# The first norm's modulation: three chunks on TensorE with the weights stationary, four row tiles on VectorE

## The chip, the cores and the metric

The kernel runs on one core of one Trainium2 chip. Its time is the device time in microseconds (us), the median of some runs; lower is better. Engines are named as in the profile: PE is TensorE's matmuls, PEld its weight loads, DVE VectorE, ACT ScalarE, POOL GpSimd, SP SyncE, whose queue issues most transfers. A row such as "L984 PE MATMUL" names the line of the kernel's code that made the instruction.

## The reference

The reference runs two blocks of two layers each over 512 tokens of width 1024 (the first block has 256 context tokens as well). What matters here is the start of the first layer of the first block:

```python
shift, scale, gate = jnp.split(jax.nn.silu(c) @ w_mod + b_mod, 3, axis=-1)
shift_c, scale_c, gate_c = jnp.split(jax.nn.silu(c_ctx) @ w_mod + b_mod, 3, axis=-1)
h = rms_norm(x, norm_g) * (1 + scale[:, None]) + shift[:, None]
hc = rms_norm(ctx, norm_g) * (1 + scale_c) + shift_c
...
p = h @ w_in
```

The vectors c and c_ctx (1024 each) are multiplied with w_mod (1024x3072). Of its 24 column blocks of 128, blocks 0 to 7 give the shift, 8 to 15 the scale and 16 to 23 the gate. The first norm needs shift and scale, 16 blocks for two vectors. Everything else of the model (attention, a Fourier and a pooling mixer, retention, a gated recurrence, two feed-forward stages) follows and depends on h. All inputs are fp32.

## The kernel before

Activations lie with the features on the 128 partitions: xT has 8 rows (q, features 128q to 128q+127) of 768 columns (512 tokens and 256 context tokens). Weights come as tiles of 128 output columns, 512 KB each. ScalarE rounds a tile to a high part (L560), GpSimd or VectorE forms the low part (L570 or L580), and PE multiplies three combinations of high and low parts of weights and h. Each engine has a program of its own, written out by hand in a fixed order, and semaphores couple them. An engine takes its instructions strictly in that order, so what stands behind a waiting instruction waits too.

Before the first weight product the kernel does this:

- SyncE (start_sync, L2030) issues, in order: the tokens in two halves (3 MB), the small columns, the lambda vectors, the two condition vectors (c and c_ctx spread over all partitions), row tiles 0 and 1, the table of constants ("squares", with the identity and the ones), chunk 0, row tiles 2 and 3, chunk 1, row tiles 4 to 7, and weight tiles 0 and 1. A row tile is one transposed column block of w_mod, 128x1024 (512 KB); a chunk is four column blocks untransposed, 1024x512 (2 MB).
- ScalarE (start_scalar, L2103) squares the 8 rows of xT, then applies Silu to the conditions in both layouts. VectorE (start_vector, L2125) adds the squares up.
- PE (norm_tensor, L979) sums the squares over the partitions with six fp32 matmuls, 128x128 weights and one moving column (L984). ScalarE and VectorE make the inverse roots, and PE spreads them with six transposes (L1003).
- PE (first_mod_tensor, L2069) multiplies chunks 0 and 1 (blocks 0 to 3 of shift and of scale): the two condition columns are the weights and 512 columns of w_mod move, 8 matmuls a chunk (L2076). The 2x512 results are copied by ScalarE (start_later_scalar, which also rounds weight tiles 0 and 1 between) and turned by 16 small matmuls on PE (L2083).
- VectorE (sum_start_rows, L2152) makes the other 8 blocks from the row tiles, listed in MOD_SUMS: each is multiplied with both condition rows and summed, two products a tile (L2161). Its program waits for all of them before it goes on.
- Then first_rows_vector (L1037) makes h row by row: scale(q) multiplies xT with gain and inverse root (L1050), ScalarE adds the shift and rounds to h_hi (L1080), rest(q) forms h_lo (L1058). scale(0) and scale(4) are preceded by first_mod_vector for their half, which adds the bias and forms the gain (L2096, L2193). The order on VectorE is scale 0, scale 1, rest 0, scale 2, then scale q, rest q-2 for q from 3 to 7, rest 6, rest 7.
- PE (first_tensor, L1241) waits for each row's h_lo and multiplies weight tiles 0 and 1, the second four rows behind the first (L597). Six instructions make up a row of a tile: three with 512 columns and three with 256. From the third weight tile on, PE goes on with L624.

## Time and profile before

| | |
|---|---|
| median of 3 runs | 2150.32 us (2150.0 to 2151.08) |
| the profiled execution | 2152.45 us |
| its span, first to last instruction | 2151.0 us |
| PE busy | 2055.7 us, 96% |
| DVE busy | 1367.5 us, 64% |
| ACT busy | 875.8 us, 41% |
| POOL busy | 128.9 us, 6% |
| mean granted clock of PE | 0.98 |
| transferred | 238.28 MB, 111 GB/s on average, 299 GB/s in the first 54 us |

The span is one profiled execution; the time reported for it includes 1.4 us around it. A busy share is an average over stages with different limits, so an edit in one stage is read in that stage's own stretch of the trace. "PEclk" is the granted share of TensorE's full clock of 2.4 GHz; 0.50 is 1.2 GHz. Matmuls are pipelined: of a run of n of one kind, the spacing is found from the run's length less one instruction, over n-1.

### The profile page before, as it was taken

To read this page: it belongs to the slowest core of one execution; us is meant where nothing else is said; L and a number is where in the kernel's file an instruction comes from. 1 tells how busy PE (TensorE), PEld (TensorE's weight loads), DVE (VectorE), ACT (ScalarE), POOL (GpSimd) and SP (SyncE) were. 2 spreads that over 40 slices of the span, in tenths; PEclk is the share of its full clock that TensorE was granted. 3 is DMA by queue.
4 is the path that set the end of the run, shared out by engine and by line. 5 is a ranking of instruction groups with operands and counts; after the bars stand their busy time and mean duration, and the time that the engine had idled before them with its cause. 6 is when DMAs were issued, how large, how long until landed. Compare 5 with 4: busy or idle time off the path is not lost.

```text
span 2151.0 us, 26210 instructions
## 1 busy us (share of the span) xinstructions
PE 2055.7 (96%) x10350; PEld 1711.5 (80%) x10350; DVE 1367.5 (64%) x1928; ACT 875.8 (41%) x1363; POOL 128.9 (6%) x160
## 2 busy tenths in 40 slices
PE   4999999989999898999999999999999999999998
PEld 1888888867787777888888888888888888888886
DVE  7667767675666776775477635656795367644554
ACT  3357665224667524223354212336313355322221
POOL 1000000121000022000000000000000000000000
PEclk8999999989999998999999999999999999999999
DMA  8312212224222355443235444533544234433332
GB/s 299 113 59 69 67 62 69 81 67 148 73 75 74 88 147 172 138 127 89 69 98 168 143 110 137 156 109 91 173 134 121 69 93 137 134 107 89 98 97 80
DMA packets 312809, 238.28 MB, mean 111 GB/s; under 512 B 7024, under 2 KB 290032, under 8 KB 312048
## 3 DMA queue, kind: packets, MB, share of 16 engines
q1 hardware_dynamic: 293536, 166.87, 26.3%
q0 software_dynamic: 18432, 67.12, 10.1%
q10 hardware_dynamic: 720, 2.62, 0.4%
q8 instruction: 83, 1.36, 0.3%
q14 instruction: 38, 0.31, 0.0%
HBM read 234.49 MB, written 2.10 MB: 110 GB/s over the span
## 4 chain that ended last, share of the span: by engine, by line
PE 82%; DVE 7%; ACT 4%; issue 3%; DMA 2%; SPq 1%; POOL 0%; DVEq 0%; ACTq 0%; POOLq 0%
PE ps L624 63%; PE ps L597 3%; PE ps L2399 2%; PE ps L1422 1%; PE ps L1403 1%; ACT a_p L1687 1%; PE ps L1404 1%; DMA mod_w_out<-in_ada_w_turned 1%; PE ps L1433 1%; PE ps L2380 1%; DMA start_mod_rows<-in_w_mod_turned 1%; PE ps L1344 1%; PE ps L2466 1%; PE ps L1293 1%; DVE w_lo_second L580 1%
## 5 line engine op out<-in xcount | busy, mean ns | idle before, releaser
L624 PE MATMUL ps<-h_second_hi,w_hi_second 128*128 128x512 f32 x1120 | 449.1, 401 | 1.9 <-ACT w_hi_second L560 1.9
L624 PE MATMUL ps<-h_second_lo,w_hi_second 128*128 128x512 f32 x1120 | 438.9, 392 | 0.0
L624 PE MATMUL ps<-h_second_hi,w_lo_second 128*128 128x512 f32 x1120 | 277.1, 389 | 0.4 <-DVE w_lo_second L580 0.4
L580 DVE TENSOR_TENSOR w_lo_second<-w_raw_second,w_hi_second 128x1024 fp32r<-128x1024 f32 x160 | 196.7, 1230 | 97.0 <-ACT w_hi_second L560 97.0
L624 PEld LDWEIGHTS ps<-h_second_hi,w_hi_second 128*128 128x128 f32 x1120 | 211.8, 189 | 47.5 <-ACT w_hi_second L560 2.7
L624 PEld LDWEIGHTS ps<-h_second_lo,w_hi_second 128*128 128x128 f32 x1120 | 211.8, 189 | 44.2 <-issue 1.9
L624 PEld LDWEIGHTS ps<-h_second_hi,w_lo_second 128*128 128x128 f32 x1120 | 210.2, 188 | 45.2 <-DVE w_lo_second L580 0.8
L624 PE MATMUL ps<-h_hi,w_hi_first 128*128 128x512 f32 (+1 forms) x592 | 208.0, 365 | 3.0 <-ACT proj L1552 1.7
L624 PE MATMUL ps<-h_lo,w_hi_first 128*128 128x512 f32 (+1 forms) x592 | 201.3, 353 | 0.0
L560 ACT ACTIVATE w_hi_second<-w_raw_second 128x1024 fp32r<-128x1024 f32 x168 | 176.0, 1049 | 42.2 <-PE ps L624 33.2
L2784 ACT ACTIVATE conv<-ps,cols 128x512 f32<-128x512 f32 x44 | 34.4, 781 | 252.3 <-PE ps L624 250.0
L624 PE MATMUL ps<-act_hi,w_hi_down 128*128 128x512 f32 x352 | 136.9, 389 | 0.0
L624 PE MATMUL ps<-act_lo,w_hi_down 128*128 128x512 f32 x352 | 136.9, 389 | 0.0
L624 PE MATMUL ps<-h_hi,w_lo_first 128*128 128x512 f32 (+1 forms) x592 | 134.9, 360 | 0.0
L2294 DVE SCALAR_TENSOR_TENSOR xT<-ps,mod,xT 128x512 f32<-128x512 f32 x48 | 36.0, 751 | 151.2 <-PE ps L624 151.2
L624 PEld LDWEIGHTS ps<-h_hi,w_hi_first 128*128 128x128 f32 x592 | 112.9, 191 | 19.2 <-issue 6.5
L624 PEld LDWEIGHTS ps<-h_lo,w_hi_first 128*128 128x128 f32 x592 | 112.9, 191 | 15.7 <-issue 3.1
L624 PEld LDWEIGHTS ps<-h_hi,w_lo_first 128*128 128x128 f32 x592 | 96.6, 193 | 14.4 <-issue 2.4
L560 ACT ACTIVATE w_hi_down<-w_raw_down 128x1408 fp32r<-128x1408 f32 x32 | 44.1, 1380 | 145.7 <-PE ps L624 140.5
L2808 DVE SCALAR_TENSOR_TENSOR conv<-ps,cols,conv 128x511 f32<-128x511 f32 x44 | 33.0, 750 | 110.2 <-ACT conv L2784 110.2
L560 ACT ACTIVATE w_hi_first<-w_raw_first 128x1024 fp32r<-128x1024 f32 x64 | 67.8, 1059 | 86.2 <-PE ps L624 56.8
L924 DVE CUSTOM_DVE_ANT_0 mod_products_in<-mod_w_in,conditions,cols 128x1024 bf16<-128x1024 f32 x57 | 73.1, 1283 | 33.4 <-DMA mod_w_in<-in_w_mod_turned 32.5
(330 smaller groups left out, 3691.1 us busy)
## 6 DMA issues: line engine op xcount, KB each, us to landing
w_raw_second<-in_w_in SPq DMA_DIRECT2D x64, 512.0 KB, 4.6
w_raw_first<-in_w_in SPq DMA_DIRECT2D x48, 512.0 KB, 3.8
mod_w_mixer<-in_ada_w_turned POOLq DMA_DIRECT2D x47, 512.0 KB, 4.0
w_raw_second<-in_w_gate SPq DMA_DIRECT2D x44, 512.0 KB, 4.0
w_raw_second<-in_w_val SPq DMA_DIRECT2D x44, 512.0 KB, 4.7
w_raw_down<-in_w_down SPq DMA_DIRECT2D x32, 704.0 KB, 4.6
mod_w_ffn<-in_ada_w_turned POOLq DMA_DIRECT2D x32, 512.0 KB, 4.0
mod_w_in<-in_w_mod_turned POOLq DMA_DIRECT2D x27, 512.0 KB, 3.8
```

What stands on the lines that cost most here:

```text
L560: k.nc.scalar.activation(hi, raw, ACT.Copy).then_inc(k.sem.weight_rounded, 1)
L580: k.nc.vector.tensor_tensor(lo, raw, hi.bitcast(F32), ALU.subtract).then_inc(k.sem.weight_split_v, 1)
L597: last = tensor.matmul(k.ps[:, bank, 0:count], w[:, cut], x[q][:, first:first + count], start=(q == 0 and n == 0), stop=(q == t.k - 1 and ...
L624: last = tensor.matmul(k.ps[:, bank, 0:count], w[:, q * P:(q + 1) * P], rows[q][:, first:first + count], start=(n == 1), stop=(n == 3 * t.k))
L924: vector.tensor_tensor_reduce(out=products[:, :], in0=w[c.buffer][:, :], in1=conditions[:, v, :], scale=1.0, scalar=bias, op0=ALU.mult, op ...
L1293: last = tensor.matmul(k.ps[:, (2, 5, 6, 3)[s - 11], 0:FX], k.f_tok[:, q, g, :], k.dft_x[:, c, q, :], start=(q == 0), stop=(q == 3))
L1344: last = tensor.matmul(k.ps[:, 7, 2 * c:2 * c + 2], k.head_sq[j][:, c * P:(c + 1) * P], k.ones_half[:, 0:P:QK], start=True, stop=True)
L1403: tensor.matmul(out, k.a_q[m][:, cut], k.a_khi[m][:, keys], start=True, stop=False)
L2294: vector.scalar_tensor_tensor(x, k.ps[:, t.parts[0][0], :], k.modulation(l, gate + t.n), x, ALU.mult, ALU.add).then_inc(k.sem.evacuated_v, 1)
L2399: last = tensor.matmul(k.banks(bank, 1024)[:, c * QK:(c + 1) * QK], k.key[:, cut], right_half(k.g_q[:, cut], half), start=True, stop=True)
L2784: scalar.activation(k.conv[:, :], product, ACT.Identity, bias=k.column("conv_b_2", 22 * l + half * FFH + i), scale=k.column("conv_w_2", 66 ...
L2808: settle_vector(k, vector.scalar_tensor_tensor(k.conv[:, 1:TX], product[:, 0:TX - 1], tap(1), k.conv[:, 1:TX], ALU.mult, ALU.add))
```

## The change

TensorE now forms three chunks, in the order shift 0 to 3, scale 0 to 3, shift 4 to 7, and VectorE only the four row tiles of scale 4 to 7. For the chunks the roles of the operands are swapped: a 128x128 block of w_mod is the stationary operand, the two condition columns move, and the result lies with the features on the partitions, so the copy by ScalarE and the turning matmuls are gone. Each chunk is 4 blocks of 8 matmuls, and a block's end is signalled. PE's program begins with start_tensor: chunk 0, the sums of squares, half of chunk 1, the transposes of the roots, the other half, chunk 2; only then first_tensor. VectorE waits for 8 block products ahead of the first half's gain and for all 12 ahead of the second's. Transfers are issued in the order of use: columns, tokens, chunk 0, conditions, row tiles 0 and 1, constants, chunk 1, row tiles 2 and 3, chunk 2, weight tiles 0 and 1, then the lambda vectors and the rest. ScalarE applies Silu to the condition columns first of all and rounds weight tiles 0 and 1 inside first_rows_scalar, ahead of rows 1 and 2. The lambda dot products on VectorE move behind the first norm's rows. Some buffers change places for it. The core of the diff:

```diff
@@ constants
-MOD_ORDER = (0, 2)
-MOD_SLOTS = 2
-MOD_SUMS = (4, 12, 5, 13, 6, 14, 7, 15)
+MOD_ORDER = (0, 2, 1)
+MOD_SLOTS = 3
+MOD_BLOCKS = MOD_COLS // P
+MOD_SUMS = (12, 13, 14, 15)
...
@@ first_rows_scalar
     norm_root(k, 0, TA)
-    start_later_scalar(k)
     for q in range(KT):
+        if q in (1, 2):
+            round_tile(k, q - 1)
...
@@ start_sync
+    sync.dma_start(k.cols[:, :], dram["columns"]).then_inc(s.columns_landed, 16)
     for half in (0, 1):
...
-    sync.dma_start(k.cols[:, :], dram["columns"]).then_inc(s.columns_landed, 16)
-    sync.dma_start(k.lamv[:, :, :, :].rearrange("p l a k -> p (l a k)"),
...
+    load_first_chunk(k, 0)
     for v in (0, 1):
         load_condition(k, 0, v, v)
     load_start_rows(k, 0)
     load_start_rows(k, 1)
     sync.dma_start(k.squares[:, :, :], dram["squares"]).then_inc(s.consts_landed, 16)
-    load_first_chunk(k, 0)
+    load_first_chunk(k, 1)
     load_start_rows(k, 2)
     load_start_rows(k, 3)
-    load_first_chunk(k, 1)
-    for m in range(4, len(MOD_SUMS)):
-        load_start_rows(k, m)
+    load_first_chunk(k, 2)
     for u in (0, 1):
         load_tile(k, u)
+    sync.dma_start(k.lamv[:, :, :, :].rearrange("p l a k -> p (l a k)"),
...
-    sync.wait_ge(s.start_summed, 2)
...
-def first_mod_tensor(k):
-
-    s, tensor, per = k.sem, k.nc.tensor, MOD_COLS // P
+def start_tensor(k):
+
+    s, tensor = k.sem, k.nc.tensor
     tensor.wait_ge(s.conditions_ready, 1)
-    for j in (0, 1):
-        tensor.wait_ge(k.first_mod_landed[j], 16)
+    first_mod_tensor(k, 0, range(MOD_BLOCKS))
+    tensor.wait_ge(s.consts_landed, 16)
+    tensor.wait_ge(s.squares_summed, 1)
+    for q in range(6):
+        last = tensor.matmul(norm_sums(k, 0)[0][:, q:q + 1], k.ssq[:, q * P:(q + 1) * P], k.ones[:, 0:1], start=True,
+                             stop=True)
+    last.then_inc(s.norm_summed, 1)
+    first_mod_tensor(k, 1, range(2))
+    tensor.wait_ge(s.norm_inverted, 1)
+    for q in range(6):
+        over = k.roots[:, q:q + 1].broadcast_to([P, P])
+        last = tensor.transpose(spread_roots(k, TA)[:, q * P:(q + 1) * P], over, k.ident)
+    last.then_inc(s.norm_spread, 1)
+    first_mod_tensor(k, 1, range(2, MOD_BLOCKS))
+    first_mod_tensor(k, 2, range(MOD_BLOCKS))
+
+def first_mod_sums(k, j):
+    return k.ps[:, (3, 7, 2)[j], 0:2 * MOD_BLOCKS]
+
+def first_mod_tensor(k, j, blocks):
+
+    s, tensor = k.sem, k.nc.tensor
+    tensor.wait_ge(k.first_mod_landed[j], 16)
+    for b in blocks:
         for q in range(KT):
-            last = tensor.matmul(k.ps[0:2, 2 + j, :], k.act_c[:, q:2 * KT:KT], k.mod_chunks[j][:, q, :],
+            last = tensor.matmul(first_mod_sums(k, j)[:, 2 * b:2 * b + 2], k.mod_chunks[j][:, q, b * P:(b + 1) * P], k.act_c[:, q:2 * KT:KT],
                                  start=(q == 0), stop=(q == KT - 1))
         last.then_inc(s.first_mod_product, 1)
-    for j in (0, 1):
-        tensor.wait_ge(s.first_mod_copied, j + 1)
-        for q in range(per):
-            at = 2 * (j * per + q)
-            last = tensor.matmul(k.ps[:, 7, at:at + 2], k.first_mod_rows[j][0:2, q * P:(q + 1) * P],
-                                 k.ident[0:2, 0:2], start=True, stop=True)
-        last.then_inc(s.first_mod_turned, 1)
...
 def first_mod_vector(k, half):
     s, vector = k.sem, k.nc.vector
-    if half == 0:
-        vector.wait_ge(s.first_mod_turned, 2)
+    for j in ((0, 1), (2,))[half]:
+        vector.wait_ge(s.first_mod_product, MOD_BLOCKS * (j + 1))
+        first = MOD_BLOCKS * MOD_ORDER[j]
         for v in (0, 1):
-            for which in (0, 1):
-                column = 8 * which + v
-                last = vector.tensor_tensor(k.mod1[:, 0, v, 8 * which:8 * which + 4], k.ps[:, 7, column:column + 8:2],
-                                            k.column("b_mod", 8 * which, 4), ALU.add)
-        settle_vector(k, last)
+            last = vector.tensor_tensor(k.mod1[:, 0, v, first:first + 4], first_mod_sums(k, j)[:, v::2],
+                                        k.column("b_mod", first, 4), ALU.add)
+    settle_vector(k, last)
     first_norm_gain(k, 0, 4 * half, 4)
     vector.wait_ge(s.norm_gain_ready, 2 * half + 2)
...
@@ start_scalar
+    scalar.wait_ge(s.columns_landed, 16)
+    scalar.activation(k.act_c[:, :], k.column("c", 0, 16), ACT.Silu).then_inc(s.conditions_ready, 1)
     for q in range(KT):
...
-    scalar.wait_ge(s.columns_landed, 16)
-    scalar.activation(k.act_c[:, :], k.column("c", 0, 16), ACT.Silu).then_inc(s.conditions_ready, 1)
     silu_conditions(k, 0, 0, (0, 1))
...
-def start_later_scalar(k):
...
@@ start_vector
-    vector.wait_ge(s.lam_landed, 16)
-    settle_vector(k, vector.tensor_tensor(k.lam_products[:, :, :, :], k.lamv[:, :, 0:4:2, :], k.lamv[:, :, 1:4:2, :],
...
     sum_start_rows(k, 0)
+    sum_start_rows(k, 1)
     norm_invert(k, 0, TA)
-    for m in range(1, len(MOD_SUMS)):
-        sum_start_rows(k, m)
+    sum_start_rows(k, 2)
+    sum_start_rows(k, 3)
     vector.wait_ge(s.start_summed, 2 * len(MOD_SUMS))
...
@@ tensor_program
-    k.nc.tensor.wait_ge(k.sem.consts_landed, 16)
+    start_tensor(k)
     for l in range(2):
-        norm_tensor(k, l, TA)
-        if l == 0:
-            first_mod_tensor(k)
+        if l:
+            norm_tensor(k, l, TA)
...
@@ vector_program
             first_rows_vector(k)
+            lam_dots_vector(k)
             bounds_vector(k)
             lam_vector(k)
```

## Rows read from the trace of the kernel before

**Rows 1.** The page: the chain that ended last, shares by engine.

```profile
PE 82%; DVE 7%; ACT 4%; issue 3%; DMA 2%; SPq 1%; POOL 0%; DVEq 0%; ACTq 0%; POOLq 0%
```

**Rows 2.** Chain of work, 0 to 110 us: start, us, what.

```profile
17.04 16.60 DMA start_mod_rows<-in_w_mod_turned
...
33.76 1.28 DVE mod_products_in L2161
...
40.68 3.25 DVE mod_products_in L2161
...
62.57 13.00 PE ps L597 x72
```

**Rows 3.** Timeline, 0 to 45 us: start, us, engine, line, operation.

```profile
16.91 0.42 DVE L2140 TENSOR_REDUCE small<-lam_products 128x4 f32<-128x256 f32 x1
...
19.02 2.72 PE L984 MATMUL ps<-squares,summed_squares 128*128 128x1 f32 x12 [19.02 <-DMA squares<-in_squares]
...
22.33 1.54 PE L1003 MATMUL ps<-squares,inverse_roots 128*128 128x128 f32 x6 [0.58 <-DVE inverse_roots L1021]
...
24.53 16.10 PE L2076 MATMUL ps<-first_mod,act_c 128*2 128x512 f32 x32 [0.66 <-DMA first_mod<-in_w_mod_first]
...
39.35 1.06 ACT L560 ACTIVATE w_hi_first<-w_raw_first 128x1024 fp32r<-128x1024 f32 x1 [4.97 <-DMA w_raw_first<-in_w_in]
...
40.49 5.65 POOL L570 TENSOR_TENSOR w_lo_first<-w_raw_first,w_hi_first 128x1024 fp32r<-128x1024 f32 x2 [40.04 <-ACT w_hi_first L560]
```

**Rows 4.** Timeline, 44 to 72 us, same columns.

```profile
49.27 2.19 DVE L1050 SCALAR_TENSOR_TENSOR norm_tmp<-xT,norm_gain,ps 128x512 f32<-128x512 f32 x4
...
55.59 0.23 DVE L2193 SCALAR_TENSOR_TENSOR norm_gain<-mod,cols 128x4 f32<-128x4 f32 x2
...
55.73 0.79 PE L597 MATMUL ps<-h_hi,w_hi_first 128*128 128x512 f32 x1 [0.81 <-DVE h_lo L1058]
...
55.85 1.14 DVE L1050 SCALAR_TENSOR_TENSOR norm_tmp<-xT,norm_gain,ps 128x512 f32<-128x512 f32 x2
...
61.38 1.14 DVE L1058 SCALAR_TENSOR_TENSOR h_lo<-norm_tmp,mod,h_hi 128x512 fp32r<-128x512 f32 x2
...
70.42 1.06 ACT L560 ACTIVATE w_hi_first<-w_raw_first 128x1024 fp32r<-128x1024 f32 x1 [2.97 <-PE ps L597]
```

**Rows 5.** Timeline of PE, around 120 and 1036 us.

```profile
120.01 1.40 PE L1344 MATMUL ps<-squares,head_sq 128*128 128x2 f32 x12
...
1035.56 1.84 PE L2466 MATMUL ps<-squares,head_square 128*128 128x1 f32 x16
1037.26 1.03 PE L2466 MATMUL ps<-squares,g_near_scores 128*128 128x1 f32 x8
```

**Rows 6.** Windows of chosen stretches: us, PE busy (instructions), PEclk, DMA, GB/s.

```profile
896.50:900.00 3.50, 3.50 (x33) 1.00 0.23 28
1035.60:1038.10 2.50, 2.50 (x25) 1.00 0.00 0
...
1039.40:1042.70 3.30, 3.30 (x10) 0.50 0.56 159
```

**Rows 7.** Windows: PE, PEld, DVE, ACT, POOL busy (instructions), PEclk, DMA, GB/s.

```profile
0.00:5.00 5.00, 0.00 (x0) 0.00 (x0) 0.76 (x2) 1.28 (x1) 0.20 (x4) 1.00 0.69 229
5.00:10.00 5.00, 0.00 (x0) 0.00 (x0) 1.92 (x2) 2.42 (x3) 0.00 (x0) 1.00 0.96 405
10.00:15.00 5.00, 0.00 (x0) 0.00 (x0) 4.50 (x5) 4.05 (x5) 0.00 (x0) 1.00 0.94 326
15.00:20.00 5.00, 0.98 (x5) 0.98 (x5) 3.62 (x10) 4.94 (x7) 0.00 (x0) 1.00 1.03 410
...
25.00:30.00 5.00, 5.00 (x8) 0.81 (x7) 3.98 (x7) 0.00 (x0) 0.00 (x0) 1.00 1.03 389
30.00:35.00 5.00, 5.00 (x13) 1.02 (x12) 2.44 (x4) 0.59 (x1) 0.00 (x0) 1.00 1.04 403
...
55.00:60.00 5.00, 4.18 (x12) 3.25 (x12) 4.93 (x12) 2.62 (x5) 0.00 (x0) 0.53 0.00 0
```

More of the change, by code:

```diff
@@ L260, in place_first @@
         self.h_lo = self.place("h_lo", [P, KT, TA], F32R)
-        self.lamv = self.place("lamv", [P, 2, 4, QK], at=low + 8192)
-        self.lam_products = self.place("lam_products", [P, 2, 2, QK], at=low + 12288)
-        self.first_mod_rows = [self.place(f"first_mod_rows{b}", [P, MOD_COLS], at=low + 14336 + 2048 * b)
-                               for b in (0, 1)]
         raw = self.top
@@ L288, in place_first @@
         self.a_pt = self.place("a_pt", [P, TA // P, P])
-        places = (raw + 8192, *(room + 4 * MOD_SLOTS * KT * MOD_COLS + 4096 * b for b in range(5)),
-                  scratch + 6 * 3072, scratch + 6 * 3072 + 4096)
+        places = (scratch + 3 * 3072, scratch + 3 * 3072 + 4096, scratch + 6 * 3072, scratch + 6 * 3072 + 4096)
         self.start_rows = [self.place(f"start_mod_rows{m}", [P, D], at=at) for m, at in enumerate(places)]
@@ L298, in place_first @@
         self.f_tok = self.place("f_tok", [P, TA // P, 2, P], at=scratch + 20480)
+        self.lam_products = self.place("lam_products", [P, 2, 2, QK], at=self.top)
         self.head_sq = [self.place(f"head_sq{j}", [P, TA]) for j in (0, 1)]
@@ L302, in place_first @@
         self.a_qz = self.place("a_query_padded", [P, 2, 2, P], F32R, at=self.top)
+        self.lamv = self.place("lamv", [P, 2, 4, QK], at=self.top)
         self.f_cw = self.place("f_cw", [P, 2, 2, P])
@@ L985, in norm_tensor @@
     tensor.wait_ge(s.squares_summed, 4 if call == 6 else call + 1)
-    if call == 0:
-        for q in range(6):
-            last = add(q, k.ssq, True, True)
-    else:
-        square = k.square if call == 1 else k.square2
-        for q in range(4):
-            add(q, k.ssq, True, False)
-        tensor.wait_ge(s.last_squared, 3 if call == 6 else call)
-        for q in range(4):
-            last = add(q, square, False, True)
-        for q in range(4, t // P):
-            add(q, k.ssq, True, False)
-            last = add(q, square, False, True)
+    square = k.square if call == 1 else k.square2
+    for q in range(4):
+        add(q, k.ssq, True, False)
+    tensor.wait_ge(s.last_squared, 3 if call == 6 else call)
+    for q in range(4):
+        last = add(q, square, False, True)
+    for q in range(4, t // P):
+        add(q, k.ssq, True, False)
+        last = add(q, square, False, True)
     last.then_inc(s.norm_summed, 1)
@@ L2109, in start_scalar @@
         scalar.activation(k.head_sq[q % 2][:, :], k.xT[:, q, :], ACT.Square).then_inc(s.start_squared, 1)
-    scalar.wait_ge(s.columns_landed, 16)
-    scalar.activation(k.act_c[:, :], k.column("c", 0, 16), ACT.Silu).then_inc(s.conditions_ready, 1)
     silu_conditions(k, 0, 0, (0, 1))
     scalar.wait_ge(s.eps_set, 1)
-def start_later_scalar(k):
-    s, scalar = k.sem, k.nc.scalar
-    for j in (0, 1):
-        scalar.wait_ge(s.first_mod_product, j + 1)
-        scalar.activation(k.first_mod_rows[j][0:2, :], k.ps[0:2, 2 + j, :], ACT.Copy).then_inc(s.first_mod_copied, 1)
-        round_tile(k, j)
 def start_vector(k):
@@ L2136, in start_vector @@
     vector.tensor_copy(k.small[:, 61:62], k.eps[:, :]).then_inc(s.squares_summed, 1)
-    vector.wait_ge(s.lam_landed, 16)
-    settle_vector(k, vector.tensor_tensor(k.lam_products[:, :, :, :], k.lamv[:, :, 0:4:2, :], k.lamv[:, :, 1:4:2, :],
-                                          ALU.mult))
-    vector.tensor_reduce(k.small[:, 2:6], k.lam_products[:, :, :, :].rearrange("p l a k -> p (l a) k"), AX, ALU.add).then_inc(
-        s.lam_dots, 1)
     vector.wait_ge(s.columns_landed, 16)
@@ L2163, in sum_start_rows, with lam_dots_vector @@
                                     accum_out=k.mod1[:, 0, v, n:n + 1]).then_inc(s.start_summed, 1)
+def lam_dots_vector(k):
+    s, vector = k.sem, k.nc.vector
+    vector.wait_ge(s.lam_landed, 16)
+    settle_vector(k, vector.tensor_tensor(k.lam_products[:, :, :, :], k.lamv[:, :, 0:4:2, :], k.lamv[:, :, 1:4:2, :],
+                                          ALU.mult))
+    vector.tensor_reduce(k.small[:, 2:6], k.lam_products[:, :, :, :].rearrange("p l a k -> p (l a) k"), AX, ALU.add).then_inc(
+        s.lam_dots, 1)
 def lam_scalar(k):
```

15 lines of the change are left out of this document (7 added, 8 removed).

## The prediction

> **What bounds the kernel now.** I read the page first: TensorE (PE) is busy 96% of the span (the table above) and carries 82% of the chain that ended last [rows 1]. So a microsecond won or lost before PE's dense part begins shows in the end time, and nothing later hands it back. Then I read the chain over the first 110 us [rows 2]. Up to 33.6 us it runs through the issue and the transfers of the row tiles that VectorE (DVE) multiplies, then through DVE's products. One of the last takes 3.25 us, most others 1.28, while GpSimd (POOL) splits the first two weight tiles beside it [rows 2, 3]. At 49.27 us DVE scales the first norm's first row [rows 4] and from 62.57 us PE holds the chain [rows 2]. PE itself is not on the chain before that: its modulation products, 16.1 us for two chunks, end at 40.6 us [rows 3], and it waits ten microseconds for h.
>
> The first norm's rows run on DVE at about 2.2 us a row. The gain of the later four rows is made at 55.59 us, row 4 is scaled from 55.85, and its h_lo, which comes three scales and three rests later, ends at 62.5. Then 72 matmuls take 13.0 us without a gap [rows 2, 4]. That is the anchor: **PE's dense part starts 6.7 us after row 4 is scaled**, because the order on DVE between the two is fixed.
>
> **What goes.** Four row tiles leave DVE (eight products of some 1.3 us), and with them the wait for the last row tile. The two copies on ScalarE and PE's 16 small transposes go too. All this lies on the present chain. The bytes stay the same: four tiles of 512 KB go and a chunk of 2 MB comes.
>
> **What comes on PE.** Each of three chunks needs four blocks of eight matmuls with 128x128 weights in fp32 and two moving columns: 96 in all. The six sums of squares, the same shape with one moving column, show twelve records [rows 3], so an fp32 matmul is two records, and the change brings 192 pairs of weight load and matmul where 32 stood. Their price is that of those twelve: 2.72 us, less the 0.35 of one record, over 11 steps is 0.214 us a record. Elsewhere the same shape costs half: eight with one column in 1.03 us, less 0.25, over 7 steps is 0.111, and twelve with two columns take 1.40 us in all [rows 5, 6]. Those run at a granted clock of 1.00, that is 2.4 GHz. In the first 29 us the rows read 1.00 too, but PE gets through 8 records of the first chunk from 25 to 30 us and 13 of the same from 30 to 35 [rows 7]; I go by the spacing and take the start, the twelve sums with it, as 1.2 GHz. So everything hangs on which level these 192 get.
>
> The trace shows a case near this one. From 1035.56 to 1038.15 us PE does nothing but 24 such records with one column, without a pause, then dense matmuls of 512 columns, and at 1039.4 the granted clock is 0.50 [rows 5, 6]. PE was busy in every slice of that stretch. So a run of these matmuls did not hold the high level, although PE was never idle, and a run some 45 us long that starts from the low level should not reach it. Against this stands one row: 32 records with 64 moving columns at the same spacing run at 1.00 all through [rows 6]. Two columns are nearer to one than to 64, so I take **0.214 us**, and keep 0.111 as the other end.
>
> The Trainium skill says otherwise. Its page "TensorE: Matmul & The Clock Gate", in the table "Why this matters for your kernels", advises to keep TensorE busy without a break to get its full clock, and its section "LDWEIGHTS (loading the stationary operand)" prices a load by its columns alone, an estimated 107 ns for 128. By that page of the Trainium skill the 192 would cost an estimated 20.5 us. By the row at the start they cost 41. The first rule is a rival below; the trace disagrees with it where PE was busy with one-column matmuls and the clock still fell.
>
> **When PE can start.** Bytes moved by 5, 10 and 15 us are 1.15, 3.17 and 4.80 MB [rows 7]. Chunk 0 now stands after the columns and the tokens, so 5.46 MB must have landed: 15 us plus 0.66 MB at 410 GB/s is 16.6. The table of constants, 6.12 MB down the present queue, is reached at 18.2 by the same count and released PE at 19.02 [rows 3, 7], so 0.8 comes on top: 17.4. The lambda vectors, which slow the stretch from 10 to 15 us, now stand behind; I take 17.2, between 16.6 and 18.
>
> **PE's new sequence**, from 17.2: chunk 0 (64 x 0.214 = 13.7) to 30.9; twelve records of the sums, 2.6, to 33.5; half of chunk 1, 6.85, to 40.35; six transposes of the roots, 1.3 by their row [rows 3], to 41.65; the other half to 48.5; chunk 2, 13.7, to 62.2, with the last record's end 62.4. Chunk 1 (10.05 MB) lands by 29 and chunk 2 (13.2 MB) by 37.5 at the same 400 GB/s, the roots are inverted by 34: PE waits for nothing. It is itself the longest thing in the start.
>
> **What DVE makes of it.** Its four row tiles cost 10.6 us and it stands at the norm_spread wait from 40 on. Chunks 0 and 1 are there at 48.8, four adds and two gains end at 49.4, and row 0 is scaled within 0.2 us of the 49.27 of before [rows 4]. So nothing is won there: the wait for eight block products replaces the DVE products one for one. Rows 0 to 3 run as before to 55.6. Then DVE waits for product 12, which sits in the middle of its queue: behind it are row 4's scale, but also the h_lo of rows 2 and 3, finished work that PE could use. It comes at 62.5; two adds (0.2) and the gains with their wait (0.3) and row 4 is scaled at 63.05, against 55.85: **+7.2 us**. PE starts the first weight tiles only after its 192 records, at 62.4. The six records of a row of one weight tile took some 2 us at the low clock (12 in 4.18 us [rows 7], the first at 55.73 [rows 4]) and take 1.08 at the high one (72 in 13.0), so rows 0 and 1 run low to 66.3, rows 2 and 3 are released at 65.4 and 67.6, and at 69.8 row 4 starts; the clock rose at 59.7 before (mean 0.53 from 55 to 60) [rows 7] with PE at such work from 52.7, and should be up by then. From there it is the same 13.0 us: +7.2 again. If the clock came up later than row 4, each low row costs 0.9 more, some 3 us at worst.
>
> **Edits at nothing.** ScalarE rounds weight tiles 0 and 1 between its first rows (1.06 us each); they landed at 39.3 [rows 3], and rest of row 1 has 1 us to spare; if not, DVE's wait for product 12 hides up to 7 us of it. POOL's two splits (5.65 us together [rows 3]) now fall beside DVE's rows 1 to 4; what they stretched before was 2 us on a product, some 4 on two [rows 2], and the same 7 us of waiting hide that. The lambda dots move behind the rows: two operations of 0.42 us (the second in [rows 3]) and their waits, about 1.1, on a DVE that has nothing on the chain until 80 us, and ScalarE, which needs them, next rounds at 70.42 after waiting for PE 2.97 us [rows 4]. With that cover gone it would be 1 us. Silu of the columns ahead of the squares: 0.2 us and at most a table load beside the token transfer. The SyncE queue has the same transfers in another order and loses one wait that nothing needs. The tokens land about 0.6 us later behind the columns; the sums have 15 us of slack.
>
> **The sum.** The removed 13 us of DVE time are replaced by PE's chain, equal for the first half and 7.2 us longer for the second. The profiled execution took 2152.45 us with a span of 2151.0; I expect a span of 2158.2, 2159.65 for that execution. The median of the runs is 2150.32, so **2157.5 us**. Bounds: a start between 16.6 and 18 gives -0.6 to +0.8, spacing 0.21 to 0.218 gives -0.9 to +0.9, a late rise of the clock up to +3.
>
> **Rivals.**
> A, full clock. PE, busy without a break from 17.2, gets 2.4 GHz after some 20 records, as the products of 512 columns did. Then chunk 0 ends at 26.5, the sums at 27.9, half of chunk 1, landed at 29, at 32.5, all of it with the transposes at 36.8, chunk 2, landed at 37, at 44.1. DVE's rows of weights end at 35.7, row 0 is scaled at 37.8, row 4 at 44.7: 11.2 us earlier, less up to some 4 for POOL's splits, which then do hit: 2139.1 to 2143. It decides from the point where the clock goes up before 25 us. For it speaks the 64-column row, against it the one-column rows. It is what the rule of the Trainium skill cited above, "TensorE: Matmul & The Clock Gate", comes to here.
> B, the clock comes up on the way, by the 128-column transposes at 41.65. Second half of chunk 1 ends at 45.2, chunk 2 at 52.3; row 4 is scaled at 53, 2.9 us early: 2147.4, not to be told from no change.
> C, slower by more: besides the low clock through the 192, the rise comes after 69.8 or chunk 0 lands at 18 or later: 2159 to 2161.5.
>
> **Chances.** Forecast with C 0.86 (C 0.12 of it), A 0.08, B 0.06. About 0.2%, 4.3 us, is what a measurement can tell from no change. The range must reach 8 in 10: 2154.0 to 2161.5 takes the forecast and C with their bounds. Slower 0.86, same 0.06, faster 0.08.
>
> **What would show it.** Right: after 17 us PE's records at the modulation line 0.213 apart and some 0.35 us long each, with no halving of the spacing before 62; DVE idle about 7 us before the adds of the second half; h_lo of row 4 at about 69.8. Wrong: records 0.11 apart, or PE waiting for a chunk, or DVE with no wait for PE.

## The result, and the profile after

| | before | after |
|---|---|---|
| median | 2149.98 us (12 runs, 2147.02 to 2152.53) | 2154.41 us (12 runs, 2152.93 to 2158.36) |
| the profiled execution | 2152.45 us | 2156.44 us |
| its span | 2151.0 us | 2155.0 us |

The ratio is 1.0023 with an interval of 1.0015 to 1.0032: the change makes the kernel slower by 4.9 us, 3.2 to 6.9. That lies inside the range and on the forecast side, 3.1 us under the forecast of 2157.5.

From the page of after, the shares of the chain that ended last by engine, for [rows 1]:

```profile
PE 84%; DVE 6%; ACT 4%; issue 3%; DMA 2%; POOL 0%; SPq 0%; DVEq 0%; ACTq 0%; POOLq 0%
```

PE carries 84% of the chain, where it had 82%. The chain of work of after over the first 110 us (start, us, what) says where the two points come from; it answers to [rows 2]:

```profile
2.10 14.75 DMA first_mod<-in_w_mod_first
...
16.99 13.78 PE ps L2090 x64
30.77 2.56 PE ps L2067 x12
33.33 6.83 PE ps L2090 x32
40.16 1.38 PE ps L2074 x6
41.54 20.29 PE ps L2090 x96
...
69.10 13.00 PE ps L593 x72
```

One transfer, then nothing but PE from 16.99 to 61.83 us: the modulation products hold the whole start. The 72 matmuls that began at 62.57 [rows 2] begin at 69.10, 6.5 us later, and take the same 13.00 us. The timeline of after, 17 to 77 us (start, us, engine, line, operation), answers to [rows 3] and [rows 4]:

```profile
16.99 13.78 PE L2090 MATMUL ps<-act_c,first_mod 128*128 128x2 f32 x64 [16.99 <-DMA first_mod<-in_w_mod_first]
...
48.73 2.19 DVE L1042 SCALAR_TENSOR_TENSOR norm_tmp<-xT,norm_gain,ps 128x512 f32<-128x512 f32 x4
...
51.66 5.31 POOL L566 TENSOR_TENSOR w_lo_first<-w_raw_first,w_hi_first 128x1024 fp32r<-128x1024 f32 x2 [51.22 <-ACT w_hi_first L556]
...
53.99 3.26 DVE L1050 SCALAR_TENSOR_TENSOR h_lo<-norm_tmp,mod,h_hi 128x512 fp32r<-128x512 f32 x2
...
61.85 0.23 DVE L2102 TENSOR_TENSOR mod<-ps,cols 128x4 f32<-128x4 f32 x2 [4.59 <-PE ps L2090]
...
62.11 0.23 DVE L2195 SCALAR_TENSOR_TENSOR norm_gain<-mod,cols 128x4 f32<-128x4 f32 x2
...
62.38 1.14 DVE L1042 SCALAR_TENSOR_TENSOR norm_tmp<-xT,norm_gain,ps 128x512 f32<-128x512 f32 x2
...
76.95 1.06 ACT L556 ACTIVATE w_hi_first<-w_raw_first 128x1024 fp32r<-128x1024 f32 x1 [2.18 <-PE ps L593]
```

Row 0 is scaled at 48.73, half a microsecond earlier than before; then DVE waits 4.59 us for PE, and row 4 is scaled at 62.38 instead of 55.85 [rows 4]. ScalarE's next rounding comes at 76.95 instead of 70.42, again 6.53 later. Windows of after (us, busy of PE, PEld, DVE, ACT and POOL, PEclk, DMA share, GB/s), for [rows 7]:

```profile
40.00:45.00 5.00, 5.00 (x25) 5.00 (x26) 0.23 (x2) 0.00 (x0) 0.00 (x0) 1.00 0.82 277
45.00:50.00 5.00, 5.00 (x25) 5.00 (x25) 1.74 (x7) 0.49 (x1) 0.00 (x0) 1.00 0.00 1
```

The transfers are over by 45 us, and PE gets through 25 records in five microseconds, as many as it did beside them from 22 to 27 us: 0.2 us each. So the price of a record does not come from the transfers. The PEclk column reads 1.00 here, as it does for the start of before, where I had read the low level from the spacing. Whether that reading is right is the first thing that the experiments had to show (e5).

### The profile page after: what moved, and what is told of

The parts are those of the page before. It is cut to its first block, busy times and chain, and to the rows that moved or that the text cites. A ratio compares the mean times of both kernels' runs of the same rounds, so it can differ in the third digit from the quotient of the medians.

```text
span 2155.0 us, 26474 instructions
## 1 busy us (share of the span) xinstructions
PE 2075.6 (96%) x10494; PEld 1746.5 (81%) x10494; DVE 1356.2 (63%) x1914; ACT 872.7 (40%) x1360; POOL 128.3 (6%) x160
## 4 chain that ended last, share of the span: by engine, by line
PE 84%; DVE 6%; ACT 4%; issue 3%; DMA 2%; POOL 0%; SPq 0%; DVEq 0%; ACTq 0%; POOLq 0%
PE ps L620 63%; PE ps L593 3%; PE ps L2401 2%; PE ps L2090 2%; PE ps L1415 1%; PE ps L1396 1%; ACT a_p L1680 1%; PE ps L1397 1%; DMA mod_w_out<-in_ada_w_turned 1%; PE ps L1426 1%; PE ps L2382 1%; PE ps L1337 1%; DMA first_mod<-in_w_mod_first 1%; PE ps L1286 1%; PE ps L2468 1%
```

## The experiments

Two questions. Why does a record cost 0.213 us and not 0.11: the clock's level, a fixed price of 128x128 weights with few moving columns, or the engine's not being busy enough? And how much of a delay at the start reaches the end: 6.5 went in and 4.9 came out. For each run I give the time at which row 4 is scaled in its profile, as its distance to the 55.85 of before, and the ratio of the times, turned into microseconds.

**e1: 64 moving columns.** The change, with the two condition columns repeated 32 times.

```diff
@@ first_mod_tensor
-            last = tensor.matmul(first_mod_sums(k, j)[:, 2 * b:2 * b + 2], k.mod_chunks[j][:, q, b * P:(b + 1) * P], k.act_c[:, q:2 * KT:KT],
+            n = 2 * MOD_COPIES
+            last = tensor.matmul(first_mod_sums(k, j)[:, n * b:n * (b + 1)].rearrange("p (o n) -> p o n", n=2),
+                                 k.mod_chunks[j][:, q, b * P:(b + 1) * P],
+                                 k.act_c[:, q:2 * KT:KT].rearrange("p (o n) -> p o n", o=1).broadcast_to([P, MOD_COPIES, 2]),
...
```

> The change, with the two condition columns repeated 32 times in the moving operand, so 64 columns move for each 128x128 weight load; the 192 records stay 192. Theory 1 (clock): the price of a record is that of the clock level, and two moving columns never bring the level up. With 64 it comes up some microseconds after 17 us, records then stand 0.11 us apart, chunk 2 waits for its landing at 37 us and ends at 44.1, row 4 is scaled at 44.7 and the time is 7 to 11 us under the kernel before, 2139 to 2143 us. Rival (fixed price): a 128x128 fp32 weight load at the start costs 0.213 us whatever the clock, for instance beside 400 GB/s of transfers; then nothing moves against the change, row 4 stays at 62.4 us and the time is some 5 us over the kernel before.

The timeline of PE in e1:

```profile
16.75 13.89 PE L2092 MATMUL ps<-act_c,first_mod 128*128 128x64 f32 x64 [16.75 <-DMA first_mod<-in_w_mod_first]
...
41.10 20.58 PE L2092 MATMUL ps<-act_c,first_mod 128*128 128x64 f32 x96
```

64 records take 13.89 us and 96 take 20.58, as with two columns: 0.213 apart to the end. Row 4 is scaled at 62.26, +6.4; the time is 2156.48 against 2150.46, ratio 1.0027 (1.0018 to 1.0036). 32 times the columns cost 0.1 us a chunk and brought nothing. I had expected them to raise the clock, since [rows 6] show 32 such records at the high level all through. That row showed a level that had been reached before and was kept; it didn't show that such records could reach it.

**e2: without the third chunk's matmuls.** DVE takes chunk 1's sums in their place.

```diff
@@ start_tensor
-    first_mod_tensor(k, 2, range(MOD_BLOCKS))
@@ first_mod_vector
-        vector.wait_ge(s.first_mod_product, MOD_BLOCKS * (j + 1))
+        vector.wait_ge(s.first_mod_product, MOD_BLOCKS * min(j + 1, 2))
...
```

> The change without the 64 records of chunk 2: the second half's gain takes chunk 1's sums in place of its own, so part of the computation is left out. Theory 1 with PE as the longest thing in the start: PE's modulation ends at 48 us, VectorE does not wait for the second half, PE's dense part starts 13.5 us earlier on PE's side and row 4 is scaled at 55.4 us plus what GpSimd's splits stretch on VectorE (one h_lo took 3.26 us in the trace of the change, 2.1 more than the others), so 55.4 to 58: about the kernel before, -0.5 to +2 us. Rival (the cost of the change lies elsewhere, in the new order of transfers, the lambda dots or the rounding moved into ScalarE's rows): the time stays 4 to 7 us over the kernel before.

Time 2150.14, ratio 1.0003 (0.9993 to 1.0012): with those 64 records gone, what is left is within the error of before. The timeline of e2 shows what is late next:

```profile
48.85 2.19 DVE L1042 SCALAR_TENSOR_TENSOR norm_tmp<-xT,norm_gain,ps 128x512 f32<-128x512 f32 x4
...
54.11 3.26 DVE L1050 SCALAR_TENSOR_TENSOR h_lo<-norm_tmp,mod,h_hi 128x512 fp32r<-128x512 f32 x2
...
57.82 1.14 DVE L1042 SCALAR_TENSOR_TENSOR norm_tmp<-xT,norm_gain,ps 128x512 f32<-128x512 f32 x2
```

Row 0 is where it is in after, row 4 at +2.0. Those two microseconds are DVE beside POOL: one row's rest, at 54.11, takes 3.26 us while POOL splits the weight tiles, and 1.14 otherwise. In after the wait for product 12 hides them. The version leaves out the sums of shift 4 to 7, so it is a measurement and not a kernel to use. The Trainium skill, page "SBUF — State Buffer", section "SBUF: two separate sides", says that a DVE instruction with two operands in SBUF and a GpSimd instruction lock a pair of ports against each other, and that the one that comes second waits for the whole of the other. The 3.26 us against 1.14 of this rest, whose operands lie in SBUF, agree with that; so does the scaling at 51.90 in after, which reads one operand from PSUM and takes its usual 2.19 us beside POOL.

**e3: the roles swapped, nothing else.** Before, with two chunks and eight row tiles, but the weights stationary, and without the copies and turns.

```diff
@@ first_mod_tensor
-        for q in range(KT):
-            last = tensor.matmul(k.ps[0:2, 2 + j, :], k.act_c[:, q:2 * KT:KT], k.mod_chunks[j][:, q, :],
-                                 start=(q == 0), stop=(q == KT - 1))
...
+        for b in range(per):
+            at = 2 * (j * per + b)
+            for q in range(KT):
+                last = tensor.matmul(k.ps[:, 7, at:at + 2], k.mod_chunks[j][:, q, b * P:(b + 1) * P],
+                                     k.act_c[:, q:2 * KT:KT], start=(q == 0), stop=(q == KT - 1))
...
```

> The kernel before with only the roles of the operands swapped for its two chunks: 128 records instead of 32 and the small turning matmuls and ScalarE's copies gone; order of transfers, row tiles and the rest as before. Theory 1: from 24.5 us the 128 records at 0.213 end at 51.9 us, past VectorE's 48.6, row 0 is scaled at 52.5 instead of 49.3: +3.2 us. Rival (full clock, records at 0.11 once PE is busy): PE ends at 39.5, VectorE's row tiles set the start as before, 0 us.

The timeline of e3:

```profile
24.68 27.44 PE L2078 MATMUL ps<-act_c,first_mod 128*128 128x2 f32 x128 [0.66 <-DMA first_mod<-in_w_mod_first]
...
52.25 0.37 DVE L2091 TENSOR_TENSOR mod<-ps,cols 128x4 f32<-128x4 f32 x4 [3.53 <-PE ps L2078]
```

The two chunks that took 16.1 us [rows 3] take 27.44, and DVE, which had waited for nothing of PE's here, waits 3.53 us. Row 4 is scaled at 59.52, +3.7. The start behaves as its arithmetic says. The time doesn't: 2150.37, ratio 1.0001 (0.9991 to 1.0011). That opened the second question, which the table below takes up.

**e4: three chunks with the old roles.** All of the change, its order of transfers and its split of the blocks, but the condition columns are the weights again, with ScalarE's copies and the turning matmuls.

```diff
@@ start_tensor
-    first_mod_tensor(k, 1, range(2))
+    first_mod_tensor(k, 1)
...
-    first_mod_tensor(k, 1, range(2, MOD_BLOCKS))
-    first_mod_tensor(k, 2, range(MOD_BLOCKS))
+    turn_first_mod(k, 0)
+    turn_first_mod(k, 1)
+    first_mod_tensor(k, 2)
+    turn_first_mod(k, 2)
@@ first_mod_tensor
+    for q in range(KT):
+        last = tensor.matmul(k.ps[0:2, first_mod_bank(j), :], k.act_c[:, q:2 * KT:KT], k.mod_chunks[j][:, q, :],
+                             start=(q == 0), stop=(q == KT - 1))
+    last.then_inc(s.first_mod_product, 1)
...
```

> The change with the roles of the operands as in the kernel before: three chunks on PE, 512 columns of w_mod moving over the two condition columns as weights, each followed by ScalarE's copy and four small turning matmuls; order of transfers, four row tiles and all else as in the change. Theory 1: 48 records; chunk 0 starts at 17, the clock comes up after about 4.5 us and chunk 0 ends at 26.2, chunk 1 (landed 29) at 36, chunk 2 (landed 37) at 45.3, its sums are turned at 47; row 0 is scaled at 39.3, row 4 at 47.8, with up to 2 us more for GpSimd's splits: 6 to 8 us under the kernel before, 2142 to 2144 us. Rival (a third chunk on PE is too much whichever operand moves): row 4 later than 55.8 us, no gain on the kernel before.

The timeline of PE and DVE in e4:

```profile
16.79 9.45 PE L2097 MATMUL ps<-first_mod,act_c 128*2 128x512 f32 x16 [16.79 <-DMA first_mod<-in_w_mod_first]
...
26.16 1.50 PE L2073 MATMUL ps<-squares,summed_squares 128*128 128x1 f32 x12
...
28.13 7.03 PE L2097 MATMUL ps<-first_mod,act_c 128*2 128x512 f32 x16 [0.46 <-DMA first_mod<-in_w_mod_first]
...
38.40 2.19 DVE L1044 SCALAR_TENSOR_TENSOR norm_tmp<-xT,norm_gain,ps 128x512 f32<-128x512 f32 x4
...
47.36 1.14 DVE L1044 SCALAR_TENSOR_TENSOR norm_tmp<-xT,norm_gain,ps 128x512 f32<-128x512 f32 x2
```

Windows of e4 for the first chunk, the sums and the second chunk:

```profile
16.80:21.60 4.80, 4.80 (x6) 0.71 (x7) 0.74 (x5) 2.37 (x3) 0.00 (x0) 1.00 1.01 408
22.00:26.00 4.00, 4.00 (x10) 0.68 (x8) 3.76 (x7) 0.72 (x2) 0.00 (x0) 1.00 1.04 393
26.20:27.60 1.40, 1.40 (x13) 1.38 (x12) 0.47 (x2) 0.00 (x0) 0.00 (x0) 1.00 1.06 395
```

Six records in the first 4.8 us, ten in the 4 us from 22 on: the spacing halves near 21.7 us, while the clock column reads 1.00 on both sides. From then on a chunk takes 7.03 us, and the twelve one-column records of the sums 1.50 instead of 2.70 us, beside transfers of the same 395 GB/s. So the sums too get half the price, with no change to their own code. Row 0 is scaled 10.9 us earlier than before, row 4 8.5 earlier. The time is **2139.72 us** against 2150.46, ratio 0.9949 (0.9937 to 0.9961), 11.0 us faster: this version beats both kernels. I had expected row 4 at 47.8, and 6 to 8 us.

**e5: a warm PE ahead of the two-column records.** The change, with eight idle matmuls of 512 columns on the tokens.

```diff
@@ start_tensor
+    tensor.wait_ge(s.x_landed0, 16)
+    for n in range(8):
+        tensor.matmul(k.ps[:, 0, :], k.xT[:, n % 4, 0:P], k.xT[:, n % 4, X_], start=True, stop=True)
```

> The change with eight idle fp32 matmuls of 512 columns (tokens times tokens, into an unused bank) on PE from the landing of the first tokens at 7.7 us, ahead of chunk 0. They add no work that the result needs and bring the clock up by about 13 us. Theory 1 (a run of two-column matmuls does not hold the high level, as the one-column run at 1036 us did not): the first records stand 0.11 apart, the clock falls within some microseconds, the rest stand 0.213 apart; at most 2 to 3 us are won, row 4 is scaled at 59.5 to 62.4 us and the time is 2 to 6 us over the kernel before. Rival (PE busy without a pause holds the clock, whatever it computes): records 0.11 apart through all 192, chunk 2 ends at 44, row 4 at 44.7 to 46, 8 to 11 us under the kernel before.

Windows of e5, the same columns:

```profile
8.10:12.00 3.90, 3.90 (x5) 1.70 (x6) 2.76 (x3) 3.25 (x4) 0.00 (x0) 1.00 0.98 403
12.00:16.90 4.90, 4.90 (x12) 1.90 (x10) 4.38 (x6) 3.38 (x4) 0.00 (x0) 1.00 1.05 401
...
17.00:22.00 5.00, 4.70 (x42) 4.72 (x42) 0.93 (x5) 2.24 (x3) 0.00 (x0) 0.98 1.01 406
22.00:26.00 4.00, 4.00 (x20) 4.00 (x21) 3.75 (x7) 1.25 (x2) 0.00 (x0) 0.50 1.05 393
26.00:30.00 4.00, 4.00 (x20) 4.00 (x20) 1.30 (x3) 0.27 (x1) 0.00 (x0) 0.50 1.03 396
...
50.00:55.00 5.00, 5.00 (x25) 5.00 (x25) 3.48 (x3) 1.80 (x4) 3.21 (x2) 0.50 0.01 3
```

The first two lines are the idle matmuls: 5 records in 3.9 us, then 12 in 4.9, so they bring the level up. Their weights are 128x128 as well; it is not the big weight loads alone that keep the clock down, and what differs is the 512 columns. The other lines decide the first question. The same records of the same line, beside the same transfers, go 42 in five microseconds while the granted clock reads 0.98, and 20 in four once it reads 0.50. Here the column itself gives the level: 0.2 us a record is 1.2 GHz, 0.11 is 2.4 GHz. And between 22 and 26 us PE and its weight loads are busy for all four microseconds, and the clock stays low, for over thirty more. Row 4 is at +2.8, at 58.62 where I had expected 59.5 at the earliest; time 2149.27, ratio 0.9993 (0.9983 to 1.0004).

The Trainium skill's advice that I had set against the forecast, to keep TensorE busy without a break ("TensorE: Matmul & The Clock Gate", "Why this matters for your kernels"), does not hold for these records: here they were busy without a break and lost the high level.

**e6: warm, and 64 columns.** e1's records, e5's idle matmuls, and three more ahead of chunk 1.

```diff
@@ start_tensor
+    tensor.wait_ge(s.x_landed0, 16)
+    for n in range(8):
+        tensor.matmul(k.ps[:, 0, :], k.xT[:, n % 4, 0:P], k.xT[:, n % 4, X_], start=True, stop=True)
...
+    for n in range(3):
+        tensor.matmul(k.ps[:, 0, :], k.xT[:, n % 4, 0:P], k.xT[:, n % 4, X_], start=True, stop=True)
     first_mod_tensor(k, 1, range(2))
```

> The 64-column version with the same eight idle matmuls ahead of chunk 0 and three more between the sums of squares and chunk 1, where PE would wait for chunk 1's landing. Theory 1b (64 columns hold the high level, as at 896 us, but do not bring it up from the low one): the granted clock is high before 17 us and stays, records 0.11 apart, chunk 0 ends at 24, chunk 1, landed at 28, at 36 with the transposes, chunk 2, landed at 37, at 44.1; row 0 is scaled at 37, row 4 at 45 to 46.5: 8 to 11 us under the kernel before. Rival (fixed price of a 128x128 fp32 load at the start, beside the transfers): records stay 0.213 apart whatever the clock, about 5 us over the kernel before.

The timeline of PE in e6, and under it its windows:

```profile
17.09 7.33 PE L2097 MATMUL ps<-act_c,first_mod 128*128 128x64 f32 x64 [0.45 <-DMA first_mod<-in_w_mod_first]
...
29.33 4.98 PE L2097 MATMUL ps<-act_c,first_mod 128*128 128x64 f32 x32 [0.93 <-DMA first_mod<-in_w_mod_first]
...
35.38 20.58 PE L2097 MATMUL ps<-act_c,first_mod 128*128 128x64 f32 x96
```

```profile
17.10:24.40 7.30, 7.30 (x66) 7.30 (x66) 3.00 (x9) 3.49 (x4) 0.00 (x0) 1.00 1.03 405
...
36.00:55.00 19.00, 19.00 (x91) 19.00 (x90) 9.35 (x20) 6.05 (x10) 5.32 (x2) 0.50 0.50 141
```

All of chunk 0 ran at the high level, 64 records in 7.33 us, where e5's two columns lost it in the middle of the same chunk. So in these two profiles 64 columns kept the level through the chunk and two did not. Then, after the one-column sums, three idle matmuls and 0.93 us of waiting for chunk 1, the clock fell at 31.7, 2.4 us into the next 64-column records, and it never came back under the 96 that followed. So 64 columns did not hold the level there either, and I had not expected that: row 4 was to be scaled by 46.5. Row 4 is scaled at 56.53, +0.7; time 2144.26 against 2149.85, ratio 0.9963 (0.9948 to 0.9979), 8.0 us faster (5.6 by the medians). That this lies in the 8 to 11 us I had expected is luck: the start stage that was to bring them ended where it does in before.

**e7 to e10: delays by themselves.** Before, with one DVE product (some 1.3 us) repeated 3, 5, 1 and 2 times ahead of the first norm. The edit of e7, with 5, 1 and 2 for the 3 in the others:

```diff
@@ start_vector
-    vector.wait_ge(s.start_summed, 2 * len(MOD_SUMS))
+    conditions, _, products = k.mod_places[0]
+    for e in range(3):
+        vector.wait_ge(s.start_summed, 2 * len(MOD_SUMS) + e)
+        vector.tensor_tensor_reduce(out=products[:, :], in0=k.start_rows[7][:, :], in1=conditions[:, 1, :], scale=1.0,
+                                    scalar=k.column("b_mod", 15), op0=ALU.mult, op1=ALU.add,
+                                    accum_out=k.mod1[:, 0, 1, 15:16]).then_inc(s.start_summed, 1)
+    vector.wait_ge(s.start_summed, 2 * len(MOD_SUMS) + 3)
```

> The kernel before with three more row-tile products on VectorE at the end of its start, repeats of the last one: a delay of 4.0 us ahead of the first norm's rows, nothing else. It asks how much of a delay of the start reaches the end, since three versions ended 1 to 3.5 us better than their start stage says. Theory a (all of it; the difference is chance in when the clock falls later): +4.0 us, interval over +2. Theory b (a later stage hides some 2 us, or PE's clock falls less often after a shift): +1 to +2.5 us.

> The same with five more products, 6.6 us: the delay that the change puts on row 4. Theory a: +6.6 us. Theory b: +4 to +5 us, as the change measured, and the difference to the version with three products again its own 2.6 us.

> The kernel before with one more product on VectorE at the end of its start: a delay of 1.3 us. Delays of 4.0 and 7.0 us in the profile measured +1.7 and +6.7 us at the end. Theory a (a start delay reaches the end whole and the difference is chance): +1.3 us. Theory c (where PE's later low-clock stretches fall depends on when the work after the start begins, so that a delay is worth its size plus or minus some 3 us): anything from -2 to +3, and the four delays together not on a line of slope one through zero.

> The same with two products, 2.7 us. Theory a: +2.7 us. Theory c: -1 to +5 us, off the line by more than its interval.

**e11: e4 with a delay.** e4 with four such products added, to see the same from the other side.

```diff
@@ start_vector
     vector.wait_ge(s.start_summed, 2 * len(MOD_SUMS))
+    for e in range(4):
+        vector.wait_ge(s.start_summed, 2 * len(MOD_SUMS) + e)
+        vector.tensor_tensor_reduce(out=products[:, :], in0=k.start_rows[3][:, :], in1=conditions[:, 1, :], scale=1.0,
...
+    vector.wait_ge(s.start_summed, 2 * len(MOD_SUMS) + 4)
```

> The version with three chunks in the old roles and four more products on VectorE, 5.3 us of work. In its profile VectorE waited 2.9 us for the turned sums ahead of row 0, scaled at 38.4; with the products row 0 is scaled at 40.8 and row 4 at 49.5 (2.1 us later). It is a second measurement of that version: 8.9 to 9.5 us under the kernel before if the first, 11.0 us under with 8.5 us in the start stage, stands; if VectorE were not what sets its rows now, the delay would cost nothing and 11 us would stay.

e8 came out as the theory of a whole delay has it (6.7 us for 6.6), though its interval reaches down to theory b. For e7 and e10 the interval takes in both theories, for e9 it lies below the 1.3 us of theory a. e11 ends 6.7 us under before (4.1 to 9.2) where I had expected 8.9 to 9.5; its row 4 is scaled at 50.01, half a microsecond late.

All runs together, sorted by the start. "Start" is the distance of row 4's scale to 55.85, from the profile; "end" is the ratio less one, times the median of before of the same runs:

| | start, us | end, us (interval) | end less start |
|---|---|---|---|
| e4 | -8.5 | -11.0 (-13.5 to -8.4) | -2.5 |
| e11 | -5.8 | -6.7 (-9.2 to -4.1) | -0.8 |
| e6 | +0.7 | -8.0 (-11.2 to -4.5) | -8.6 |
| e9 | +1.3 | -1.7 (-3.9 to +0.6) | -3.0 |
| e2 | +2.0 | +0.6 (-1.5 to +2.6) | -1.3 |
| e10 | +2.5 | +1.5 (-1.3 to +4.3) | -1.0 |
| e5 | +2.8 | -1.5 (-3.7 to +0.9) | -4.3 |
| e3 | +3.7 | +0.2 (-1.9 to +2.4) | -3.5 |
| e7 | +4.0 | +1.7 (-1.1 to +4.5) | -2.3 |
| e1 | +6.4 | +5.8 (+3.9 to +7.7) | -0.6 |
| after | +6.5 | +4.9 (+3.2 to +6.9) | -1.6 |
| e8 | +7.0 | +6.7 (+4.1 to +9.0) | -0.4 |

A delay of 1.3, 2.5 or 4.0 us alone can't be told from none, and 7.0 us comes through. In all twelve rows the end lies below the start, by 0.4 to 4.3 us and once by 8.6. For most of them the interval takes in the full start shift; for e3, e5, e6 and e9 it doesn't. The twelve are not independent: e1 to e4 share one set of runs of before, e5 to e8 another, e9 to e11 a third, and the 55.85 is the same profile throughout. That profile is no outlier in its start, since row 4 of e9, e10, e7 and e8 stands where their 1, 2, 3 and 5 products of 1.3 us put it, to 0.4 us.

Where those microseconds go can be seen in single profiles. The windows of before, over two stretches later in the program:

```profile
702.00:706.00 4.00, 3.44 (x25) 3.28 (x26) 3.02 (x5) 0.78 (x2) 0.53 (x1) 1.00 0.25 55
...
1698.10:1704.90 6.80, 6.80 (x22) 5.64 (x22) 0.87 (x1) 0.91 (x1) 0.00 (x0) 0.50 0.26 77
```

Windows of after, over the stretches that answer to these and to the one at 1039.4 in [rows 6], and one at 656 us:

```profile
656.50:662.50 6.00, 6.00 (x20) 4.73 (x19) 3.20 (x7) 4.23 (x9) 0.00 (x0) 0.50 0.00 0
711.20:714.40 3.20, 3.20 (x16) 3.10 (x15) 1.88 (x4) 0.28 (x1) 0.53 (x1) 0.50 0.34 109
1046.80:1050.20 3.40, 3.40 (x20) 2.87 (x19) 0.89 (x1) 0.93 (x1) 0.00 (x0) 1.00 0.32 82
1702.50:1709.30 6.80, 6.80 (x46) 6.08 (x44) 1.23 (x1) 2.83 (x3) 0.00 (x0) 1.00 0.19 55
```

The timeline of ScalarE, the same rounding behind the last stretch, in before and then in after:

```profile
1708.91 1.05 ACT L560 ACTIVATE w_hi_second<-w_raw_second 128x1024 fp32r<-128x1024 f32 x1
```

```profile
1713.34 1.05 ACT L556 ACTIVATE w_hi_second<-w_raw_second 128x1024 fp32r<-128x1024 f32 x1
```

ScalarE's roundings are the same 262 instructions in both kernels, so they show how late after is at each point. It is 6.4 to 6.7 us late from 77 to 617 us. Then its clock is low for 3.4 us longer than before's near 656, and the distance is 8.1; it falls for 3.4 us at 711, where before's stays high, and the distance is 9.7; it is 9.1 behind 815. At 1039 the clock of before falls for 3.4 us, with PE busy all through, and at 1698 for 6.8; that of after falls at neither place, and the distance is 7.6 and then 4.4. Between these places it stays where it is, nearly always to 0.15 us. So in these two profiles the code carries the start delay along whole, and what changes it, up or down, is where the low level comes and what work it meets. The profile of e9 has a fall of 3.4 us near 1700, and that of e11 has both, each for 3.4 us:

```profile
1033.60:1036.80 3.20, 3.20 (x12) 2.62 (x10) 0.00 (x0) 0.00 (x0) 0.00 (x0) 0.50 0.57 159
1692.30:1695.50 3.20, 3.20 (x9) 2.62 (x10) 0.47 (x1) 0.52 (x1) 0.00 (x0) 0.50 0.39 111
```

The other ten profiles have neither. Between 80 and 2120 us the profiles of before and after have the most low clock of all, 58 us each; the others have 41 to 55. An estimate for each profile, its start shift plus half of the difference in that low time, gives the difference of the profiled times to 1.1 us in ten of the twelve; it is 3.0 too low for e2 and 2.5 too high for after. Over the 28 runs of before beside e9 to e11 the mean granted clock goes from 0.984 to 0.980 as the time goes from 2144.3 to 2156.0 us. This also says where most of e6's 8.6 us are. Against before it is late by 0.7 us at 80 us, and early by 1.3 at 659, 4.0 at 1047 and 7.1 at 1709, with steps at the places where before's clock fell (near 650, 1039 and 1698) and e6's did not. Nor is it this execution alone: over e6's eight the mean granted clock is 0.983, against 0.982 in the 31 of before beside them, although the start of e6's profile has 27 us of recorded low clock and that of before 17. Why e6 falls less often later is not shown. **Open:** whether the start time itself steers these falls, which the column "end less start" hints at, all of one sign. It does not fix them: e1 and after start 0.1 us apart, and their profiles have 41 and 58 us of low clock. A profile is one execution, and one kernel's executions differ by 5 to 12 us among themselves, so whether a start of a given length gets fewer falls on average is not shown.

## Why the prediction was right, point by point

- **The price of a record**, "the value 0.214": right. 64 records in 13.78 us, less 0.35, over 63 steps is 0.213, and e5 shows with the clock column beside it that this is the low level. The reading of [rows 7] by its spacing, against a column of 1.00, was what the forecast hung on; e4, where the column reads 1.00 while the spacing halves, shows that it gives no level ahead of its first change in a profile.
- **"The trace shows a case near this one"**: right in what it concluded, lucky in the case. The fall at 1039.4 came 1.2 us behind the run of one-column records, under records of 512 columns, and it does not come in every execution. The timeline of after has the same run (the same 1.84 and 1.03 us), and the stretch behind it, from 1046.8, reads 1.00:

```profile
1044.69 1.84 PE L2468 MATMUL ps<-squares,head_square 128*128 128x1 f32 x16
1046.39 1.03 PE L2468 MATMUL ps<-squares,g_near_scores 128*128 128x1 f32 x8
```

  Eleven of the thirteen profiles have no fall there. So this run of 2.6 us did not show that such records lose the level. What shows it is e5, where the clock fell 4.5 us into two-column records that ran without a gap, and after, where it did not rise under them in 45 us.
- **"When PE can start"**, 17.2: it was 16.99, 0.2 early.
- **"PE's new sequence"**: sums from 30.63 (30.9), transposes from 40.02 (40.35), last product at 61.8 (62.4). No wait for a chunk anywhere.
- **"What DVE makes of it"**: 0.7 us too much. Row 0 was scaled at 48.73 (49.4) and row 4 at 62.38 (63.05), so the shift is 6.5 where the sum had 7.2. Of the 0.7, PE accounts for 0.6 (0.2 of its start, the rest of its sequence), and the adds and gains took 0.53 instead of 0.65. Row 4's h_lo, which has to come before PE's 72 matmuls, followed after the same 6.7 us, as the anchor had it.
- **"Edits at nothing"**: the POOL splits did stretch DVE's rests, by 2.1 us, and DVE's wait of 4.59 us for product 12 hid that; e2 takes the wait away and the two microseconds appear. The wait was 2.4 us shorter than the 7 that I had counted on, mostly by this stretch.
- **"A microsecond won or lost before PE's dense part begins shows in the end time, and nothing later hands it back"**: right of the code, too strong of the time. Up to 617 us after's delay stands unchanged, but each place where the clock is low in one execution and not in the other moves it, in after by 1.6 to 3.1 us. The forecast had no term for that. By the medians 4.4 of 6.5 us arrived, by the ratio 4.9, and its interval (3.2 to 6.9) takes in all 6.5, so for this change a loss behind the start is not shown; e3 and e9, whose intervals lie under their start shifts, make it likely that a delay can be lost. Of the 3.1 us by which the forecast was too high, 0.7 are the term above, 0.3 a median of before that came out lower over more runs, and 2.1 are this.
- **The rivals.** A, full clock, did not happen: two-column records neither raised the level (after) nor kept one that they were given (e5). By the spacing of PE's records the clock came up at 65.9, four microseconds into the dense part, so B (a rise on the way at the transposes) fell as well; it is also in time for row 4, so C has nothing in it.

What the change gives away is now plain. At one level both roles cost the same: a chunk is 16 records of 0.43 us or 64 of 0.11 at 2.4 GHz, about 7 us, and twice that at 1.2. In e4 the level came up after six wide records, in five microseconds; in after no rise came in 45. The last product ends at 61.8 us in after and at 44.8 in e4. So 17 us of PE's time go for what the swap saves, three copies of 0.6 us and some 3 us of turning matmuls. The rest of the change, three chunks on PE, transfers in the order of use and what moved with them, is worth the 11 us that e4 gains; no run takes these apart.

## What to carry to other kernels

Choose the operand roles of small products by what they do to TensorE's clock, not by the instructions they save: in the start of this program, before anything had raised the clock, operands of 512 moving columns reached 2.4 GHz, and those of 2 or 64 ran the whole stretch at 1.2. Read the level from the spacing of like records wherever the profile's clock column has not yet shown a change. And where executions of one kernel differ by 5 to 12 us, as here, measure a shift of the start by the start's own stretch: a few microseconds there need not appear in the end time. Nor should one place where the clock fell in one profile be read as the effect of what ran before it; look at the same place in a second profile.

## What was unexpected of the hardware

- A busy PE is not what keeps the clock high: with PE and its loads busy in all of 22 to 30 us, e5 stood at a granted 0.50, reached at 21.8 from the high level, with records of 128x128 weights and two columns.
- 64 moving columns instead of two cost next to nothing (13.89 against 13.78 us for 64 records at the low level). They kept a high level for the 7.3 us of a chunk in e6 and lost it in the next, and did not bring one up in 45 us (e1), nor again after that fall.
- The clock fell in some profiles and not in others at the same place behind the start, where the kernels have the same code, with PE fully busy (1039 and 1698 us), for 3 to 7 us at half speed each time. Between such places the distance of two kernels stays the same to some 0.15 us over hundreds of microseconds (after against before).
